# Input loads ahead of the modulation weights, and layer 0's modulation taken in two halves with the input's transposes between

## What was changed

The four input loads are issued ahead of all weights. The units come in the order 0, 2, 1, 3, so that the first half of the columns (k-tiles 0 to 3) has its shift and its scale after two units. Transposes of the input are put between the rides: pieces 0 to 3 in units 2, 1 and 3, pieces 4 and 5 behind the last ride, 6 and 7 behind the last selection. ScalarE and VectorE scale and split pieces 0 and 1, then 2 and 3, then 4 to 7 in steps of their own (`split_h`). The scale factors are made by halves. The buffers of the first 21 chunks are given by a list, and the rope tables are loaded in two parts.

```diff
+FIRST_LANDING = (7, 11, 8, 12, 5, 9, 6, 10, 0, 1, 2, 3, 4, 8, 12, 11, 0, 1, 2, 3, 4)
...
-            mod(0, 0)
+            place(modulation_unit(0, 0))
             steps.append(("vectors",))
-            mod(0, 1)
-            mod(0, 2)
-            steps.append(("turn_h", l, 0))
-            mod(0, 3)
-            modulation_due()
+            place(modulation_unit(0, 2))
+            steps.append(("modulation", 0, 0))
+            steps.append(("modulation", 0, 2))
+            steps.append(("split_h", (0, 1)))
+            place(modulation_unit(0, 1))
+            steps.append(("split_h", (2, 3)))
+            place(modulation_unit(0, 3))
+            steps.append(("modulation", 0, 1))
+            steps.append(("modulation", 0, 3))
+            steps.append(("split_h", (4, 5, 6, 7)))
...
-            for c in range(RAW_SLOTS):
-                weights(c)
             for t in ALL_TILES:
                 x = dram["ctx"] if t in CTX_TILES else dram["x"]
                 sp.dma_start(X[:, t, :], x[0, P * (t % 2):P * (t % 2) + P, :]).then_inc(S.sem(f"x{t}_landed"), 16)
-            for c in range(RAW_SLOTS, len(chunks)):
+            for c in range(len(chunks)):
                 weights(c)
...
                     for n in range(len(u.chunks)):
-                        while late and late[0][0] <= n:
-                            turn(*late.pop(0)[1])
-                        if n == 1 and j:
-                            select(l, j - 1, "wide")
-                        ride(u, n, "wide")
+                        if (j, n) == (2, 1):
+                            select(0, 0, "wide")
+                        if (j, n) == (3, 2):
+                            select(0, 1, "wide")
+                        for k in {(2, 2): (0,), (2, 3): (1,), (1, 3): (2,), (3, 0): (3,)}.get((j, n), ()):
+                            turn(*h_piece(0, k, "turn"))
+                        ride(u, n, "out" if j % 2 else "wide")
+                    if j == 3:
+                        for k in (4, 5):
+                            turn(*h_piece(0, k, "turn"))
                     return
...
+                for half in range(2) if l == 0 else ():
+                    if j == half + 2:
+                        a = VEC["norm_g"] + 4 * half
+                        g = VCOL[:, a:a + 4].unsqueeze(2).to_broadcast([P, 4, 2])
+                        v.scalar_tensor_tensor(out=HA[:, 0, 4 * half:4 * half + 4, :],
+                                               in0=MODV[:, 0, KD + 4 * half:KD + 4 * half + 4, :], scalar=1.0, in1=g,
+                                               op0=ALU.add, op1=ALU.mult).then_inc(*S.up("h_affine", (0, half)))
```

More of the change, by code:

```diff
@@ L189, in with_turn @@
         steps[n] = ("gemm", steps[n][1], before)
[L191 to L201, removed]
     steps.append(("condition",))
@@ L219, in plan @@
             steps.append(("turn_h", l, 0))
-        steps.append(("turn_h", l, 1))
+            steps.append(("turn_h", l, 1))
         gemm("mla_c", ("kvc", l), ALL_TILES, ("h", l), w_in, D, OFF_KV, KVR + ROT, off=QR)
@@ L565, in program, with landed_before @@
         summed = {sums.at[m] for u in units for _, sums, m in u.riders}
-        extra = RAW_SLOTS + 2 * PART_SLOTS
-        def landing(c):
[L570 to L575, removed]
+        first = len(FIRST_LANDING)
+        landed_in = list(FIRST_LANDING) + [(c - first) % RAW_SLOTS for c in range(first, len(chunks))]
+        def landed_before(c):
+            same = [b for b in range(max(0, c - first), c) if landed_in[b] == landed_in[c]]
+            return same[-1] if same else None
+        last_in_part = [max(c for c in range(first) if landed_in[c] == RAW_SLOTS + n) for n in range(2 * PART_SLOTS)]
+        def landing(c):
+            n = landed_in[c]
+            times = landed_in[:c + 1].count(n)
+            if n < RAW_SLOTS:
+                return RAW[:, n], (S.sem(f"w_landed{n}"), 16 * times)
+            return MORE[:, n - RAW_SLOTS], (S.sem(f"more_landed{n - RAW_SLOTS}"), 16 * times)
         first_unit = {0: ("av", 0, 0), 1: ("bqk", 0, 0, 0), 2: ("cx", 0), 3: ("av", 3, 0)}
@@ L679, in weights @@
             def weights(c):
-                if c >= extra:
-                    before = c - RAW_SLOTS if c >= extra + RAW_SLOTS else c - extra
+                before = landed_before(c)
+                if before is not None:
                     sp.wait_ge(*S.at("w_low" if before in part_of else "mod_added" if before in summed else "w_used",
@@ L736, in _ @@
             for n in range(2):
+                load(CSM[:, n, :, :], dram["k_rope_mla"][n].rearrange("(t p) f -> p t f", p=P), "rope_mla_landed")
+            pool.wait_ge(*S.at("w_low", to_split[9]))
+            for n in range(2):
                 load(CSH[:, n, :, :], dram["k_rope_hd"][n].rearrange("(t p) f -> p t f", p=P), "tables_landed")
-                load(CSM[:, n, :, :], dram["k_rope_mla"][n].rearrange("(t p) f -> p t f", p=P), "tables_landed")
                 load(CSB[:, n, :, :], dram["k_rope_b"][n].rearrange("(t p) f -> p t f", p=P), "tables_landed")
@@ L790, in _ @@
             pool.wait_ge(S.sem("small_landed"), 16 * 10)
-            pool.wait_ge(S.sem("tables_landed"), 16 * 6)
+            pool.wait_ge(S.sem("tables_landed"), 16 * 4)
         @block.tensor
@@ L830, in gemm @@
                 if u.kind == "mod":
-                    l, j = u.key[1:]
+                    j = u.key[2]
                     for n in range(len(u.chunks)):
-                        while late and late[0][0] <= n:
-                            turn(*late.pop(0)[1])
-                        if n == 1 and j:
-                            select(l, j - 1, "wide")
-                        ride(u, n, "wide")
+                        if (j, n) == (2, 1):
[8 more added lines that the diff above has]
+                            turn(*h_piece(0, k, "turn"))
                     return
@@ L885, in ride @@
                 once(left_ready(u.left, k0))
-                if pool == "wide":
-                    once(S.at("banks_cleared"))
+                once(S.at("banks_cleared"))
                 if n == 0:
@@ L928, in modulation @@
                     sum_up(l, j)
-                elif j > 2:
+                elif j > 1:
                     select(l, j, "wide")
+                    if j == 3:
+                        for k in (6, 7):
+                            turn(*h_piece(0, k, "out"))
             def sum_up(l, j):
@@ L954, in norm, with h_piece @@
                 pass
+            def h_piece(l, k, pool="turn4"):
+                return (("turn", "h", l, k), [(XN[:, t, P * k:P * k + P], P * t) for t in ALL_TILES], pool,
+                        [("normed_ctx" if t in CTX_TILES else "normed", (l, t, k // 4)) for t in ALL_TILES])
             def turn_h(l, half):
[L957 to L960, removed]
+                turn_late(half, [h_piece(l, k) for k in range(4 * half, 4 * half + 4)])
+            def split_h(which):
+                pass
             def turn_h2(i, half):
@@ L1212, in _ @@
             todo = dict(gemm=gemm, vectors=vectors, condition=condition, modulation=modulation, norm=norm, small=small,
-                        turn_h=turn_h, turn_h2=turn_h2, mla_norm=mla_norm, turn_c=turn_c, turn_qk=turn_qk,
+                        turn_h=turn_h, split_h=split_h, turn_h2=turn_h2, mla_norm=mla_norm, turn_c=turn_c,
+                        turn_qk=turn_qk,
                         attend_first=attend_first, attend=attend, head_norm=head_norm, turn_y=turn_y,
@@ L1250, in prepare @@
                     act.wait_ge(*landed)
-                    act.wait_ge(*S.at("w_used", to_split[n - PART_SLOTS] if n >= PART_SLOTS else RAW_SLOTS + n))
+                    act.wait_ge(*S.at("w_used", to_split[n - PART_SLOTS] if n >= PART_SLOTS else last_in_part[n]))
                     nc.scalar.activation(WH[:, n % PART_SLOTS, 0:kt, 0:width], raw[:, 0:kt, 0:width],
@@ L1269, in gemm @@
                 if u.kind == "mod":
+                    if u.key[2] == 3:
+                        prepare(1)
                     take_modulation(u.key)
-                    if u.key == ("mod", 0, 3):
-                        prepare(1)
+                    if u.key[2] == 3:
+                        prepare(2)
                     return
@@ L1429, in norm @@
                 if l == 0:
+                    load_table(ACT.Sqrt)
                     for t in tiles:
@@ L1433, in norm @@
                     last.then_inc(*S.up("squares", 0))
-                    load_table(ACT.Sqrt)
                 for t in tiles if l > 1 else ():
@@ L1456, in turn_h @@
                 for k in range(KD) if half else ():
-                    if l == 0 and k == 2:
-                        prepare(PART_SLOTS)
                     key = ("turn", "h", l, k)
@@ L1472, in turn_h, with split_h @@
                     nc.scalar.activation(HH[:, k, :], dst, ACT.Copy).then_inc(*S.up("turned_high", key))
+            def split_h(which):
+                for k in which:
```

(58 more changed lines are left out.)

## The computation

```python
silu_c = jax.nn.silu(c); silu_cc = jax.nn.silu(c_ctx)
for l in range(DEPTH):
    mod_lat = silu_c @ w_mod[l] + b_mod[l]          # w_mod[l]: 1024 x 3072
    mod_ctx = silu_cc @ w_mod[l] + b_mod[l]
    ...
    shift, scale, gate = jnp.split(mod_lat[:, None, :], 3, axis=-1)
    h_lat = rms_norm(x, norm_g) * (1.0 + scale) + shift
    h_ctx = rms_norm(ctx, norm_g) * (1.0 + scale_c) + shift_c
    qc_l, kvc_l, kr_l, ... = split_cols(h_lat @ w_in)
    qc_c, kvc_c, kr_c, ... = split_cols(h_ctx @ w_in)
```

## The kernel as it stood

| | |
|---|---|
| median of 3 runs | 2456.81 us (2456.47 to 2458.81) |
| the profiled execution | 2456.88 us, span 2455.1 us |
| TensorE matmul busy | 2398.4 us, 98% of the span |
| VectorE busy | 1473.4 us, 60% |
| ScalarE busy | 1189.7 us, 48% |
| mean DMA rate | 130 GB/s |
| mean granted TensorE clock | 0.997 |

### Its profile

How to read it: one execution, slowest core, us unless ns; L and a number is a source line. 1 busy time by engine, 2 the same in 40 slices (tenths; PEclk the granted TensorE clock), 3 DMA queues, 4 the chain that set the end, 5 groups by cost and what they waited for, 6 DMA issues and landing times.

```text
span 2455.1 us, 33378 instructions
## 1 busy us (share of the span) xinstructions
PE 2398.4 (98%) x12741; PEld 2009.2 (82%) x12741; DVE 1473.4 (60%) x2517; ACT 1189.7 (48%) x2276; POOL 29.7 (1%) x55
## 2 busy tenths in 40 slices
PE   6999999899999999899999999999999999999999
PEld 5978888678888888788887888878888888888887
DVE  3564564776657444665547676665679844566565
ACT  5553223653247332564336455464466654544643
POOL 2000000000000000000000000000000000000000
PEclk9999999999999999999999999999999999999999
DMA  8212453124530222233421622555555561655654
GB/s 251 91 44 87 154 164 102 44 88 136 155 103 10 78 86 83 64 125 122 150 89 44 190 94 86 198 172 178 165 186 187 186 189 43 214 176 163 197 167 134
DMA packets 165007, 318.80 MB, mean 130 GB/s; under 512 B 10470, under 2 KB 22624, under 8 KB 164336
## 3 DMA queue, kind: packets, MB, share of 16 engines
q1 hardware_dynamic: 161552, 303.67, 38.8%
q0 software_dynamic: 3296, 12.98, 1.9%
HBM read 313.46 MB, written 3.15 MB: 129 GB/s over the span
## 4 chain that ended last, share of the span: by engine, by line
PE 90%; DVE 6%; ACT 2%; issue 1%; DMA 0%; SPq 0%; DVEq 0%; ACTq 0%
PE bank L867 24%; PE bank L869 24%; PE bank L868 24%; PE bank L910 6%; PE bank L1049 5%; DVE neg_max L2183 1%; PE bank L1011 1%; DVE w_low_part L1738 1%; PE bank L1022 1%; PE bank L1177 1%; PE bank L1110 1%; PE bank L1136 0%; PE bank L939 0%; PE bank L1028 0%; PE bank L1025 0%
## 5 line engine op out<-in xcount | busy, mean ns | idle before, releaser
L1738 DVE TENSOR_TENSOR w_low_part<-w_raw,w_high_part 128x1024 fp32r<-128x1024 f32 (+3 forms) x544 | 636.8, 1186 | 511.8 <-ACT w_high_part L1252 509.1
L1252 ACT ACTIVATE w_high_part<-w_raw 128x1024 fp32r<-128x1024 f32 (+3 forms) x544 | 552.0, 1031 | 688.3 <-PE bank L869 688.1
L867 PE MATMUL bank<-w_high_part,h_high 128*128 128x512 f32 (+3 forms) x2128 | 818.3, 385 | 8.5 <-DVE h_low L2068 3.1
L869 PE MATMUL bank<-w_high_part,h_low 128*128 128x512 f32 (+3 forms) x2128 | 807.9, 380 | 0.0
L868 PE MATMUL bank<-w_low_part,h_high 128*128 128x512 f32 (+3 forms) x2128 | 806.9, 379 | 0.0
L867 PEld LDWEIGHTS bank<-w_high_part,h_high 128*128 128x128 f32 x2128 | 401.3, 189 | 85.8 <-issue 7.0
L869 PEld LDWEIGHTS bank<-w_high_part,h_low 128*128 128x128 f32 x2128 | 400.9, 188 | 74.9
L868 PEld LDWEIGHTS bank<-w_low_part,h_high 128*128 128x128 f32 x2128 | 401.5, 189 | 71.1 <-issue 0.2
L1555 ACT ACTIVATE stage<-bank,neg_max 128x512 f32<-128x512 f32 (+1 forms) x240 | 147.3, 616 | 123.4 <-DVE neg_max L2183 70.6
L1049 PE MATMUL bank<-v,probs_turned 128*128 128x128 f32 x1280 | 173.3, 275 | 0.0
L910 PEld LDWEIGHTS bank<-ident,stage 128*128 128x128 f32 (+1 forms) x1112 | 127.1, 139 | 51.5 <-issue 38.7
(11 more groups left out here) (309 smaller groups left out, 2482.9 us busy)
## 6 DMA issues: line engine op xcount, KB each, us to landing
w_raw<-in_w_in_dram SPq DMA_DIRECT2D x160, 512.0 KB, 3.4
w_raw<-in_a_w_in_dram SPq DMA_DIRECT2D x96, 512.0 KB, 4.2
w_raw<-in_b_w_in_dram SPq DMA_DIRECT2D x80, 512.0 KB, 4.6
w_raw<-in_w_branch_dram SPq DMA_DIRECT2D x48, 512.0 KB, 4.1
w_raw<-in_w_mod_dram SPq DMA_DIRECT2D x40, 512.0 KB, 4.4
w_raw<-in_a_w_out_dram SPq DMA_DIRECT2D x32, 512.0 KB, 4.5
w_raw<-in_c_w_in_dram SPq DMA_DIRECT2D x32, 512.0 KB, 4.3
w_raw<-in_w_out_dram SPq DMA_DIRECT2D x16, 512.0 KB, 4.0
```

The source lines that it names most:

```text
L867: pe.matmul(o, high, wh, start=(k == 0), stop=False)
L869: mm = pe.matmul(o, low, wh, start=False, stop=(k == u.kt - 1))
L1252: nc.scalar.activation(WH[:, n % PART_SLOTS, 0:kt, 0:width], raw[:, 0:kt, 0:width], ACT.Copy).then_inc(*S.up("w_high", c))
L1738: v.tensor_tensor(WL[:, s, 0:kt, 0:width], raw[:, 0:kt, 0:width], WH[:, s, 0:kt, 0:width].bitcast(F32), ALU.subtract).then_inc(*S.up("w_lo ...
```

## Expected

TensorE was taken to bound the kernel except at the start, bound by DMA and a chain the change removes. First product 6.7 us earlier plus 1.8 us of transposes made 8.5 us: 2448.5 us, range 2445.0 to 2453.0.

## Timing with the edit

| | before | after |
|---|---|---|
| median | 2456.89 us (10 runs, 2456.04 to 2459.07) | 2450.07 us (10 runs, 2449.20 to 2452.31) |
| the profiled execution | 2456.88 us, span 2455.1 | 2452.31 us, span 2450.5 |
| first product with `w_in` starts | 40.43 us | 38.70 us |
| first matmul of 384 columns (end of the first two products) | 57.29 us | 52.11 us |

What follows compares the result with a forecast made beforehand.

Steps and rivals of the forecast that it cites:

- TensorE-bound behind the start, so the gain reaches the end whole: From the first product with w_in at 40.4 us: TensorE busy nearly without a gap, the start's gain kept whole.
- The last chunk of `w_mod` lands at 30.7 us: At the start: DMA brings 20 loads, 10.5 MB, at 387 GB/s; last landing at 30.7 us, before as after.
- The rides keep up with DMA: At the start, after the change: rides follow the landings, so the first product starts near 33.7 us, 6.7 us earlier.
- 16 transposes out of the product: Inside the first product, at 46.2 us: 1.8 us of transposes go into the wait for DMA.
- The dip stays, nothing counted for it: Clock granted at 0.50 at 41 to 44 us, costing some 2.4 us: expected to remain, somewhat moved, no gain counted.
- The splits of the second half keep up: During the first products: ScalarE and VectorE need about 6.5 us each, TensorE has 6 us of products; no waits counted.

## Review

### Why the prediction was right in the total and wrong in its steps

The change was measured at 2450.07 us, 6.8 us under the 2456.89 of the kernel before (ratio 0.9971, 0.9964 to 0.9979); 2448.5 was forecast. The total was inside the stated 2445.0 to 2453.0, in part by luck: of the 6.7 us by which the first product with `w_in` was to start earlier 5 us did not come, and about half of that was made up by a slow-clock stretch that went away and had been counted as nothing. In what follows a ride is 8 small matmuls on one chunk of the modulation weights `w_mod`, a selection the 8 matmuls that turn a unit's sums into columns, and the dip the stretch behind 38.8 us in which the clock of TensorE was granted at half.

**Main cause of the gain.** The first product starts 1.7 us earlier, 16 transposes no longer lie inside the products (1.2 us net), and the products no longer run at half clock for their first 5 us (2.2 us). Both parts of the change carry the gain, and nearly add up: the input loads first, alone, gave 2.7 us (0.9987, 0.9978 to 0.9996); the units reordered and the transposes between the rides, alone, gave 4.4 us (0.9982, 0.9974 to 0.9991); both gave 6.8. What they do is seen by two marks, the start of the first product with `w_in` and the first matmul of 384 columns, which ends the first two products:

| profiled kernel | first product | 384 columns | between | clock in between |
|---|---|---|---|---|
| before | 40.43 | 57.29 | 16.86 | half until 45.6 us |
| input loads first, alone | 38.47 | 54.31 | 15.84 | half until 41.3 us |
| interleaving alone | 40.20 | 53.61 | 13.41 | full |
| the change | 38.70 | 52.11 | 13.41 | full |
| before, with filler ahead of the product | 43.16 | 57.78 | 14.62 | full |
| before, with input loads first and filler | 41.05 | 55.74 | 14.69 | half until 41.3 us |

The load order moves the start by 1.5 us (with the interleaving, 40.20 to 38.70) to 2.0 us (without, 40.43 to 38.47). Interleaving shortens the products: with the clock at full they take 14.62 us with 16 transposes inside and 13.41 without, 1.2 us; the rest of the 16.86, 2.2 us, is the clock granted at half in the first 5 us of the kernel before. For the profiled pair this is 1.7 + 1.2 + 2.2 = 5.2 us (by unrounded values), where 1.7 is the start from 40.43 to 38.70. The medians differ by 6.8; the profiled execution of the changed kernel took 2452.31 us, 2.2 above its median. Where it lost these 2.2 us is not shown. 0.6 us of the gain at the mark is lost by the end, and the profile has a further dip far behind the change, which the kernel before has not at its place (stretches of the changed kernel, then of the one before: clock, sixth figure behind the comma):

```profile
1288.00:1296.00 8.00, 6.32 (x36) 4.54 (x32) 7.75 (x19) 6.04 (x17) 0.00 (x0) 0.79 0.00 0
```
```profile
1291.00:1299.00 8.00, 6.31 (x43) 4.08 (x42) 6.24 (x15) 5.01 (x13) 0.00 (x0) 1.00 0.05 18
```

Point by point:

- **TensorE-bound behind the start, so the gain reaches the end whole: right.** 5.2 us at the mark, 4.6 us between the spans of the profiled pair, 6.8 between the medians.
- **The last chunk of `w_mod` lands at 30.7 us: 2.1 us too early.** The sum divided the bytes of 20 loads by the rate from 8 us on and left out what the queue carries beside them: by 33 us 11.4 MB had been moved in the changed kernel, 0.9 MB more than the 10.5 of the sum. 0.15 MB of that are small loads, the rest is parts of later chunks in flight. Where TensorE was fast enough to wait for it, the last ride began on landing, at 32.8 us with fillers between the first rides and at 33.0 us with the input loads first alone. The first ride shows it too: it began at 11.9 us, and 15 more chunks at 0.524 MB / 0.387 = 1.355 us give 32.3.
- **The rides keep up with DMA: wrong, and this is the step that failed and cost most.** It put the first product at 33.7 us; it came at 38.7. Until 33 us TensorE ran at half pace: a ride took 1.03 us and a selection 1.87, against 0.61 and 1.05 later. From 16 us on it had almost no slack, and each of the moved transposes (1.1 us for four) lengthened its backlog instead of hiding behind DMA; the last ride began some 3 us behind the landing. The profile's clock column read 1.00 in that stretch; the durations of the same matmul early and late told the truth, and were in the trace before (32 in 3.59 us, then 24 in 1.48). With 32 transposes ahead of the rides and 18 between the first ones, which raised the clock for most of the rides, they took 0.61 us and TensorE did wait for DMA. The start was then still only 1.2 us earlier, because the clock fell again for the tail, and the median was 2450.29 us. With the input loads first alone the rides kept up too: the clock was up by 25 us, and what held the first product back to 38.47 us was the last chunk and then 3.07 us of waiting for the split. Why the clock rose 8 us later with the transposes between the rides, no run shows. The Trainium skill, "TensorE: Matmul & The Clock Gate", Part 1, states 1.2 GHz as the default of the idle array; the trace agrees, half pace from the first ride on.
- **16 transposes out of the product: right, 1.8 us, but not free.** Inside the products TensorE now waits where it did not: at 45.68 us, for the low part of a weight chunk. Net, 1.2 us.
- **The dip stays, nothing counted for it: wrong, to the good side.** It was not there in the changed kernel, worth 2.2 us. The mean granted clock of each execution, from which a dip of 6.8 us takes 0.0014, is 0.998 or 0.999 in all ten of the changed kernel and 0.997 in 41 of the 44 of the kernel before that ran beside the experiments. In the kernel before the 3 us in which TensorE is idle ahead of the first product are needed for the dip: with 24 transposes put there alone the mean is 0.998 or 0.999 in all eleven executions. The time fell by 2.0 us by the medians, to 2455.42 us, which is not clear of the noise (0.9983 to 1.0001). It is not the whole story, as with the input loads first the clock fell ahead of that idle time, in the last selection, with the filler and without it. The changed kernel has no such idle time, its last transposes run up to the first product; that this is why it has no dip is likely and not shown, since no run puts the idle time back into it.
- **The splits of the second half keep up: nearly.** The products last 0.8 us longer than their matmuls: 96 of 0.131 us are 12.6 us of the 13.4. Most of it lies at 42.06 and 45.68 us, where TensorE waits for the low part of a weight chunk. VectorE made these at 41.25 and 44.88 us, each behind a step of the split.

### What to carry to other kernels

At the start of a kernel, read TensorE's pace from the duration of one and the same matmul early and late, not from a clock column alone (here 1.03 and 0.61 us for one ride under a clock of 1.00); then ask whether work put "into the wait for DMA" really has a wait to go into. Filler work pays only if it lasts up to the moment that counts: 32 transposes ahead of the rides raised the clock, which fell again before it was of use. When two edits act on one start, measure each alone: here either gave part of the gain (2.7 and 4.4 of 6.8 us), by different means.

### What the runs showed of the hardware

- In the kernels before and after, the granted clock is shown as 1.00 until the first change on record, and the array is at half pace there (a ride 1.03 us, later 0.61). Where the low clock is on record (0.50 from 14 to 32 us, in the kernel with 32 added transposes), the same rides take the same 1.03 us.
- When the clock rises varies from run to run: in two programs alike up to 39 us, the rides went from half to full pace at 28.5 us in one and behind 33 us in the other. The first product then started 2.7 us later (the last selection ended at 37.4 and at 40.1 us). In two others alike up to 13 us, the same 32 transposes took 5.08 and 6.27 us. The Trainium skill, "TensorE: Matmul & The Clock Gate", Part 1, says that the number of matmuls at the low clock is run-variable; these traces agree.
- TensorE can be busy by the profile and stay at half pace: in the changed kernel it was busy 7.98 of 8 us from 16 to 24 us with rides, selections and transposes, and stayed at half pace until 33 us. With the input loads first alone it did 32 ride matmuls back to back from 20.4 us (3.59 us) and was at full pace by 25 us, and 32 transposes back to back from 3.7 us were at full pace before their end.
- The clock also fell without a long pause ahead: with 50 transposes of the identity matrix added ahead of and between the first rides it fell at 32.8 us, where TensorE had been busy 3.69 of 4 us from 28 to 32 us and its longest wait since 20 us was 0.81 us.
